# Sample attention: the values product in two fp32r parts, high and low probabilities side by side

**Trace summary.** One profiled execution on the slowest core, in us unless ns is written; L12 is line 12 of the kernel. 1 busy time (PEld: TensorE's weight loads), 2 busy tenths in 40 slices (PEclk: granted clock), 3 DMA queues, 4 the chain that ended last, 5 costly groups with the idle time before them and its releaser, 6 DMA issues.

```text
span 946.6 us, 13602 instructions; the slowest of 8 cores (942.0 to 946.6 us)
## 1 busy us (share of the span) xinstructions
PE 911.9 (96%) x5533; PEld 690.0 (73%) x5533; DVE 600.6 (63%) x624; ACT 547.0 (58%) x692; POOL 86.9 (9%) x132
## 2 busy tenths in 40 slices
PE   4899999999999999999999999999999999999996
PEld 4678988998889988888879756666666666656553
DVE  5885653443342333435252479999898898887886
ACT  5747643433232333424242479998888888777775
POOL 0000000000101110100100002220101001011111
PEclk9999999999999999999999999999999999999999
DMA  9699957388975255365476897999999999999992
GB/s 277 226 261 248 271 168 237 115 258 225 227 203 166 93 219 201 118 224 176 141 229 207 266 336 238 340 343 345 335 341 340 345 337 341 340 344 333 344 341 77
DMA packets 34227, 240.90 MB, mean 254 GB/s; under 512 B 5048, under 2 KB 5208, under 8 KB 8232
## 3 DMA queue, kind: packets, MB, share of 16 engines
q1 hardware_dynamic: 30692, 227.81, 74.8%
q0 software_dynamic: 3472, 12.21, 4.4%
HBM read 237.63 MB, written 19.12 MB: 271 GB/s over the span
## 4 chain that ended last, share of the span: by engine, by line
PE 77%; DMA 13%; DVE 6%; ACT 2%; issue 1%; SPq 1%; ACTq 0%; DVEq 0%
DMA w_raw<-in_w_up 7%; PE unit_b L508 5%; PE unit_a L508 5%; PE unit_b L509 5%; PE unit_b L510 5%; PE unit_a L509 5%; PE unit_a L510 5%; DMA w_raw<-in_w_down 4%; PE unit_a L487 3%; PE unit_a L488 3%; PE unit_a L489 3%; PE unit_b L487 3%; PE unit_b L488 3%; PE unit_b L489 3%; DVE w_low L1322 2%; DMA w_raw<-in_w_own 2%
## 5 line engine op out<-in xcount | busy, mean ns | idle before, releaser
L1322 DVE TENSOR_TENSOR w_low<-w_raw,w_high 128x1024 fp32r<-128x1024 f32 (+1 forms) x270 | 447.5, 1694 | 74.5 <-ACT w_high L976 74.4
L976 ACT ACTIVATE w_high<-w_raw 128x1024 fp32r<-128x1024 f32 (+1 forms) x270 | 377.4, 1434 | 192.8 <-PE unit_b L510 127.7
L508 PE MATMUL unit_a<-x_parts,w_high 128*128 128x260 f32 x400 | 114.7, 287 | 1.6 <-DVE w_low L1322 1.6
L508 PE MATMUL unit_b<-x_parts,w_high 128*128 128x258 f32 x400 | 115.3, 288 | 0.0
L509 PE MATMUL unit_a<-x_parts,w_high 128*128 128x260 f32 x400 | 113.6, 284 | 0.0
L509 PE MATMUL unit_b<-x_parts,w_high 128*128 128x258 f32 x400 | 113.6, 284 | 0.0
L510 PE MATMUL unit_a<-x_parts,w_low 128*128 128x260 f32 x400 | 113.0, 282 | 0.0
L510 PE MATMUL unit_b<-x_parts,w_low 128*128 128x258 f32 x400 | 112.3, 281 | 0.0
L1341 DVE TENSOR_TENSOR unit<-unit_b,inv_rms 128x258 f32<-128x258 f32 x27 | 11.5, 427 | 156.2 <-PE unit_b L510 156.1
L508 PEld LDWEIGHTS unit_a<-x_parts,w_high 128*128 128x128 f32 x400 | 75.6, 189 | 6.4 <-issue 5.1
L508 PEld LDWEIGHTS unit_b<-x_parts,w_high 128*128 128x128 f32 x400 | 75.2, 188 | 1.8 <-issue 1.6
(11 more groups left out here) (356 smaller groups left out, 1436.7 us busy)
## 6 DMA issues: line engine op xcount, KB each, us to landing
w_raw<-in_w_up SPq DMA_DIRECT2D x88, 1024.0 KB, 20.2
w_raw<-in_w_down SPq DMA_DIRECT2D x44, 1024.0 KB, 31.8
w_raw<-in_w_units SPq DMA_DIRECT2D x27, 1024.0 KB, 7.5
w_raw<-in_w_own SPq DMA_DIRECT2D x20, 1024.0 KB, 7.4
w_raw<-in_w_out SPq DMA_DIRECT2D x12, 1024.0 KB, 5.6
out_k_moved<-in_cache_k SPq DMA_DIRECT2D x14, 584.0 KB, 10.3
out_v_moved<-in_cache_v SPq DMA_DIRECT2D x14, 584.0 KB, 13.6
w_raw<-in_w_out_late SPq DMA_DIRECT2D x4, 1024.0 KB, 5.7
```

The costliest lines, as they stand in the source:

```text
L508: pe.matmul(out, WH[s][:, w], XH[:, k, t], start=k == 0, stop=False)
L976: act.activation(WH[part][:, n], RAW[slot][:, n], ACT.Copy).then_inc(hi_done, 2 // len(pieces(c)))
L1322: dve.tensor_tensor(WL[part][:, n], RAW[slot][:, n], WH[part][:, n].bitcast(F32), ALU.subtract).then_inc(lo_done, 2 // len(pieces(c)))
```

**Timings so far.**

| what | value |
|---|---|
| median of 3 runs | 950.21 us (950.05 to 955.82) |
| profiled execution | 948.4 us, its span 946.6 us |
| spans of the 8 cores | 942.0 to 946.6 us, mean granted clock 0.993 to 0.996 |
| PE busy | 911.9 us, 96% of the span |
| weight loads into PE (PEld) | 690.0 us, 73% |
| DVE, ACT, POOL busy | 600.6, 547.0 and 86.9 us |
| bytes moved by DMA | 240.90 MB |
| the chain that ended last | PE 77%, DMA 13%, DVE 6% |

**Computes.**

```python
def dilated_branch_sample(q, k_all, v_all, window, dil, slopes):
    ...
    s = jnp.einsum('bqhd,bqkhd->bhqk', q, kg) * (SWA_HD ** -0.5)
    s = s - slopes[:, None, None] * (dil * steps).astype(F32)
    s = jnp.where(valid, s, -jnp.inf)
    lse = jax.nn.logsumexp(s, axis=-1)
    o = jnp.einsum('bhqk,bqkhd->bqhd', jnp.exp(s - lse[..., None]), vg)
    return o, lse.transpose(0, 2, 1)
```

**Modification.** The sample's product with the cached values is made in fp32r parts. ACT writes the cached values' high part (`cache_v_high`), and DVE overwrites the values by their low part (`cache_v_low`). The transposed probabilities get a high part in 4 columns and a low part in 4 columns beside it, 8 columns of weights in all. Each of the 7 blocks is then multiplied twice: the 8 columns with the high values, and the 4 high columns with the low values. The result has 8 rows, which the turning product adds in pairs: it is now a plain product with `sample_sums` in place of a transpose. The row sums are wanted on 8 rows too, so a one-column product with `sample_twice` copies them, and DVE takes their reciprocals from the bank. The copy of the values stands on ACT ahead of the exponentials. The convolution loads move on POOL's queue from ahead of the heads to behind the last head's products, because the high values use their place in memory until then.

```diff
     KO, s = place("cache_k", [P, NOLD], s)
+    VL, _ = place("cache_v_low", [P, KB * HD], s, F32R)
     VO, s = place("cache_v", [P, KB * HD], s)
...
-    PTS, s = place("probs_sample_t", [P, KB + 1, NQ], s)
+    PTS, s = place("probs_sample_t", [P, KB, 2 * NQ], s, F32R)
+    PTO, s = place("probs_sample_own_t", [NT, NQ], s)
...
+    VH, r = place("cache_v_high", [P, KB * HD], o_q, F32R)
...
         def turn_probs(h):
...
+            pe.matmul(M1[0:2 * NQ, N - 1:N], TWICE, SM[0:NQ, 28:29], start=True, stop=True, skip_group_check=True)
...
         def mix_values(h):
-            pe.wait_ge(pt_read, 4 * (h + 1))
+            pe.wait_ge(pt_read, 3 * (h + 1))
...
-            pe.wait_ge(v_old_in, 16 * (h + 1))
+            pe.wait_ge(vo_low, h + 1)
+            pe.wait_ge(ps_low, h + 1)
...
-            out = T1[0:NQ, 2 * P:3 * P]
+            out = T1[0:2 * NQ, 2 * P:3 * P]
             for j in range(KB):
-                pe.matmul(out, PTS[:, j, :], VO[:, j * HD:(j + 1) * HD], start=j == 0, stop=False)
-            pe.matmul(out, PTS[0:NT, KB, :], VTO[:, :], start=False, stop=True).then_inc(pv_done, 1)
+                v = slice(j * HD, (j + 1) * HD)
+                pe.matmul(out, PTS[:, j, :], VH[:, v], start=j == 0, stop=j == KB - 1, skip_group_check=True)
+                pe.matmul(out[0:NQ, :], PTS[:, j, 0:NQ], VL[:, v], start=False, stop=False, skip_group_check=True)
+            pe.matmul(out[0:NQ, :], PTO[:, :], VTO[:, :], start=False, stop=True, skip_group_check=True).then_inc(pv_done, 1)
...
-            turn(T1[:, 3 * P + PQ:3 * P + NT], MROW[0:NQ, 1, :], NQ).then_inc(m_turned, 1)
+            pe.matmul(T1[:, 3 * P + PQ:3 * P + NT], MROW[0:2 * NQ, 1, :], SUMS, start=True, stop=True, skip_group_check=True).then_inc(m_turned, 1)
...
+        def values_high(h):
+            act.wait_ge(v_old_in, 16 * (h + 1))
+            if h:
+                act.wait_ge(pv_done, h)
+            act.activation(VH[:, :], VO[:, :], ACT.Copy).then_inc(vo_high, 1)
...
             if h >= 2:
                 mixed_high(h - 2)
+            values_high(h - 1)
             exps(h - 1)
...
         for n in split_at(OUT_C - 1) + split_at(OUT_C):
             hi(n)
+        values_high(HEADS - 1)
         exps(HEADS - 1)
...
+        def values_low(h):
+            dve.wait_ge(vo_high, h + 1)
+            dve.tensor_tensor(VL[:, :], VO[:, :], VH[:, :].bitcast(F32), ALU.subtract).then_inc(vo_low, 1)
+        def probs_low(h):
+            first = (1 + NBLK) * PQ
+            dve.wait_ge(ps_high, h + 1)
+            dve.wait_ge(pt_read, 3 * (h + 1))
+            dve.reciprocal(SM[0:2 * NQ, 29:30], M1[0:2 * NQ, N - 1:N]).then_inc(inv_done, 1)
+            dve.tensor_tensor(PTS[:, :, NQ:2 * NQ], M1[:, first:first + KB * NQ].rearrange("p (b q) -> p b q", b=KB), PTS[:, :, 0:NQ].bitcast(F32), ALU.subtract).then_inc(ps_low, 1)
...
             softmax_out(h - 1)
             unit_out(12 + 2 * h, 1)
+            values_low(h - 1)
...
+            probs_low(h - 1)
             unit_out(13 + 2 * h, 0)
...
         softmax_in(HEADS - 1)
+        values_low(HEADS - 1)
         for n in split_at(OUT_C - 1) + split_at(OUT_C):
             lo(n)
         softmax_out(HEADS - 1)
+        probs_low(HEADS - 1)
...
-        pool.wait_ge(qt_done, 2)
-        alone()
-        for dst, name in ((WC[:, :, :], "w_conv"), (BC[:, :], "b_conv"), (CIN[:, :, :], "conv_in")):
-            pool.dma_start(dst, A[name]).then_inc(conv_in, 16)
         for h in range(HEADS):
...
+        pool.wait_ge(pv_done, HEADS)
+        alone()
+        for dst, name in ((WC[:, :, :], "w_conv"), (BC[:, :], "b_conv"), (CIN[:, :, :], "conv_in")):
+            pool.dma_start(dst, A[name]).then_inc(conv_in, 16)
```

More of the change, by code:

```diff
@@ L171 @@
 CONSTANTS = (("tri", 112), ("own_sums", 216), ("own_groups", 8), ("own_causal", 72), ("ident", 128), ("row_masks", 8),
-             ("g_ffn", 16), ("g_gla", 8))
+             ("g_ffn", 16), ("g_gla", 8), ("sample_sums", 8), ("sample_twice", 8))
 class Order:
@@ L242, in build @@
     assert r <= o_q
+    VH, r = place("cache_v_high", [P, KB * HD], o_q, F32R)
+    assert r <= o
     WC, r = place("w_conv", [P, 3, 2 * FT], o_q)
@@ L321, in build @@
     IDENT, MASKS, GF, GG = NEWC[:, 0:128], NEWC[:, 128:136], NEWC[:, 136:152], NEWC[:, 152:160]
+    SUMS, TWICE = NEWC[0:2 * NQ, 160:164], NEWC[0:NQ, 168:176]
     ET, o = place("decay_total", [P, GH, 2], o)
@@ L384, in build @@
     oms_done, osqrt_done = sem("oms_done"), sem("osqrt_done")
+    vo_high, vo_low, ps_high, ps_low = [sem(n) for n in ("vo_high", "vo_low", "ps_high", "ps_low")]
     score_done, s_read, max_done, exp_done, inv_done = sem("score_done"), sem("s_read"), sem("max_done"), sem("exp_done"), sem("inv_done")
@@ L619, in turn_probs @@
             else:
-                pe.wait_ge(pt_read, 4 * h)
+                pe.wait_ge(pt_read, 3 * h)
+                pe.wait_ge(ps_low, h)
+            pe.matmul(M1[0:2 * NQ, N - 1:N], TWICE, SM[0:NQ, 28:29], start=True, stop=True, skip_group_check=True)
             turn(M1[0:PQ, 0:PQ], PR_[:, 0:PQ], PQ)
@@ L1008, in probs_out @@
             act.activation(PTP[:, 1:1 + NBLK, :], M1[0:BLK, PQ:first].rearrange("p (b q) -> p b q", b=NBLK), ACT.Copy).then_inc(pt_read, 1)
-            act.activation(PTS[:, 0:KB, :], M1[:, first:first + KB * NQ].rearrange("p (b q) -> p b q", b=KB), ACT.Copy).then_inc(pt_read, 1)
-            act.activation(PTS[0:NT, KB, :], M1[0:NT, first + KB * NQ:first + (KB + 1) * NQ], ACT.Copy).then_inc(pt_read, 1)
+            act.activation(PTS[:, :, 0:NQ], M1[:, first:first + KB * NQ].rearrange("p (b q) -> p b q", b=KB), ACT.Copy).then_inc(ps_high, 1)
+            act.activation(PTO[:, :], M1[0:NT, first + KB * NQ:first + (KB + 1) * NQ], ACT.Copy).then_inc(pt_read, 1)
+        def values_high(h):
[3 more added lines that the diff above has]
+            act.activation(VH[:, :], VO[:, :], ACT.Copy).then_inc(vo_high, 1)
         def mixed_rows(h):
@@ L1016, in mixed_rows @@
             act.activation(MROW[:, 0, :], T1[0:PQ, P:2 * P], ACT.Copy, scale=SM[0:PQ, 23:24]).then_inc(mrow_done, 1)
-            act.activation(MROW[0:NQ, 1, :], T1[0:NQ, 2 * P:3 * P], ACT.Copy, scale=SM[0:NQ, 29:30]).then_inc(mrow_done, 1)
+            act.activation(MROW[0:2 * NQ, 1, :], T1[0:2 * NQ, 2 * P:3 * P], ACT.Copy, scale=SM[0:2 * NQ, 29:30]).then_inc(mrow_done, 1)
         def mixed_high(h):
@@ L1373, in softmax_out @@
             dve.reciprocal(SM[0:PQ, 23:24], SM[0:PQ, 22:23]).then_inc(inv_done, 1)
-            dve.wait_ge(exp_done, 2 * h + 2)
-            dve.reciprocal(SM[0:NQ, 29:30], SM[0:NQ, 28:29]).then_inc(inv_done, 1)
+        def values_low(h):
[7 more added lines that the diff above has]
+            dve.tensor_tensor(PTS[:, :, NQ:2 * NQ], M1[:, first:first + KB * NQ].rearrange("p (b q) -> p b q", b=KB), PTS[:, :, 0:NQ].bitcast(F32), ALU.subtract).then_inc(ps_low, 1)
         def mixed_low(h):
@@ L1587, in _ @@
         softmax_out(HEADS - 2)
+        values_low(HEADS - 2)
+        probs_low(HEADS - 2)
         mixed_low(HEADS - 2)
@@ L1855, in _constants @@
         "row_masks": masks, "tri": r[:, None] > r[None, :],
-        "ident": np.eye(P),
+        "ident": np.eye(P), "sample_sums": np.concatenate([np.eye(NQ)] * 2), "sample_twice": np.concatenate([np.eye(NQ)] * 2, 1),
     }
```

**Effect.** The kernel now needs 0.98% more time.

The changed kernel takes 960.33 us (median of 4 runs, 957.95 to 961.66) beside 950.13 us for the kernel before (4 runs): a ratio of 1.0098, interval 1.0072 to 1.0125. On another chip, with 4 and 13 runs, the same two stood at 958.18 and 947.75, ratio 1.0104 (1.0090 to 1.0118). So the change makes the kernel 1% slower; I had forecast 958.0. The profiled execution took 957.95 us against my sum of 956.2. Its slowest core is core 7.

A forecast was written before the change was run, and what follows sets the result against it. PE was taken to bound attention and the DMA's weight stream the feed-forward after it. The sum 948.4 - 3.4 (PE) + 2.8 (head 0) + 5.2 (head 7) + 3.2 (clock) = 956.2, 958.0 on the median's scale; range 953 to 978 us.

The forecast's parts named there:

- The pace of the narrow fp32r product: PE's product of the sample's values with the cache: 62 ns per 128-column fp32r product, saving 0.66 us a head.
- The three rivals on it: A narrow fp32r product takes 219 ns (975.6 us, chance 0.32), 109 ns (963.3, 0.07) or 87 ns (960.8, 0.07).
- PE's net saving: PE in attention: faster products less the added small products save 0.42 us a head, 3.4 for eight.
- Heads 1 to 6, ACT and DVE: ACT's added copy (0.95 us) and DVE's subtraction (1.08) are hidden at these heads, and cached values land in time: no cost.
- Head 7's stall: PE waits 4.8 us for exponentials held behind the cached values' landing, 5.2 in all with the low probabilities.
- Head 0's stall: PE waits 2.8 us at turn_probs, as copy and exponentials follow the cached values' landing after 9.8 us.
- The clock: Half clock on PE behind the idles at heads 0 and 7 loses 1.6 us each, 3.2 together.
- The rival in which the clock does not fall: Stalls come at heads 0 and 7 but PE's clock stays full: 954.8 us, chance 0.08.
- The convolution loads: Moved on POOL's queue behind the last head's products, they fall where the DMA had room: cost nothing.
- Passing to the end: The feed-forward's full DMA stretch starts when attention is through, so a shift of attention shifts the end, in both directions.
- The rival on the other side: Cached values land in time at heads 0 and 7, no wait, only PE's saving left: 946.8 us, chance 0.09.
- this case: The forecast as summed, both stalls and the clock's fall included: 953 to 960 us with terms at their ends, chance 0.37.

The follow-up runs named there:

- both repairs: The changed kernel with the cached values' copies behind the exponentials and their loads issued earlier: 945.65 us, ratio 0.9976 to the kernel before (third chip).

**Why the prediction was right, and which terms were off.**

The direction, the two places and the way from the cached values' landing through ACT to PE held. One step was missed (the table load at head 0) and three terms were mis-sized: head 7's stall, the clock at head 0 and, less, PE's saving. Their errors largely cancelled, so it is partly luck that the total came out so near. Point by point:

- **The pace of the narrow fp32r product.** I took 62 ns, it is 59. The three rivals on it (219, 109 and 87 ns), with chances of 0.46 together, are out. The Trainium skill ("TensorE: Matmul & The Clock Gate", "Back-to-back issue gap") gives about 81 ns for such a stream. This trace does not agree, and the measurement decides: 59 ns over 14 and 58.5 over 28 products in a row, with weights of 4 and 8 columns.
- **PE's net saving.** Predicted 0.42 us a head, 3.4 in all. Measured in the middle part, six heads: 226.9 - 224.7 = 2.2, 0.37 each; over all, 264.4 - 261.4 = 3.0. The steps: mix_values gives 0.70, the doubling product takes back 0.12 to 0.13, the turn of the mixed rows 0.16 (0.46 us against 0.30). I had 0.24 for the last two together, sized by the small transposes; it is 0.29.
- **Heads 1 to 6, ACT and DVE.** At no cost, as forecast: the middle part is the same 224.7 us on all cores, and no wait is recorded there.
- **Head 7's stall, mis-sized.** Predicted 5.2 us, measured 2.7 ahead of turn_probs and 0.5 at the chunk behind it (PE waits for the last halves of w_low, as the step said): 3.2. I took the landing of 9.4 us from the kernel before; it was 7.6 here, and 7.4 to 8.8 on the other cores. With 1.8 us off the landing, 3.4 was to be expected. In the kernel before it was 9.0 to 10.2 on the eight cores; why it was shorter here stays open.
- **Head 0's stall, a step missed.** Predicted 2.8, measured 4.4, with the landing at 9.8 us exactly as taken. Of the 1.6 that are missing the table load is 1.28 us; the load was also issued 0.5 us later, counted from the first scores (5.3 us behind them, 4.8 before), and the two exponentials followed each other a little faster. I had looked at the exponentials of heads 3 and 7, where the table is already there, and not at the first one of the program.
- **The clock, mis-sized at head 0.** Predicted 1.6 each, from the earlier trace rows; measured 2.8 and 1.7 on core 7. There the longer idle time went with the longer stretch at 1.2 GHz, but not on every core (see the last section). The rival in which the clock does not fall was right for head 0 of cores 0 and 6 alone.
- **The sum on core 7.** Head 0: 4.4 + 2.8 - 0.4 = 6.8 against 6.3 measured. Head 7: 3.2 + 1.7 - 0.4 = 4.5 against 4.3. Outside attention two differences that no term covers went against each other: this core began its first scores at 283.8 us and core 3 before at 280.6, and its part behind attention was 2.2 us shorter. One candidate, not tested, is the half clock of the earlier trace rows: before, core 3 had it at the residual, and in the changed kernel no core does.
- **Cores differ.** I worked out one core. On core 0 PE idles for 1.9 us at head 0 and 3.0 at head 7, on core 7 for 4.4 and 2.7, and before the change no such difference existed in attention. In the mean of the cores the span grew by 8.8 us (943.7 to 952.5) and attention by 7.3; the slowest core's 9.6 is more, and its attention grew by 8.5.
- **The convolution loads** cost nothing, as forecast: landing within 5.8 us, no wait.
- **Passing to the end.** Held, in both directions: the idle stretch of the DMA moves with attention, and what follows attention keeps its length within 1 to 2 us.
- **The rival on the other side** (values land in time, 946.8) did not happen. Its price was about right: with both repairs the kernel stands at 0.9976 of before, 2.3 us below, and attention is 3.0 shorter, against the 3.4 of that rival.
- **The range.** Its upper end for this case, 960, follows from the ends of the terms. Its lower end of 953 does not: with both stalls and the clock at nothing the sum gives 946.8.

**What to carry to other kernels.**

When an operation that waits for a load is put ahead of others on an in-order engine, take the landing time of that load under the traffic of its place, and add all that stands behind the wait until another engine needs it, the table load included. Check the first and the last pass of a loop by themselves: six of eight passes were free here, and the two others turned a gain of 2 to 3 us into a loss of 10. Either repair took the whole stall away: issue the load earlier, or put the operation behind what others wait for.

**What I had not expected of the hardware.**

- The fp32r products with 4 or 8 columns of weights start 59 ns apart while each weight load lasts 88 ns (87, 88 and 91 ns, the least, the median and the most for the high values): the loads overlap one another.
- A table load on ACT took 1.28 us. The Trainium skill ("ScalarE: Activation LUTs", "What ACT_TABLE_LOAD costs") gives 1283 ns for the instruction, and this trace agrees.
- On core 7 an idle time of 4.4 us on PE was followed by 5.5 us of work at 1.2 GHz and one of 2.7 us by 3.4. On core 0, after 1.9 us idle at head 0, the mean granted clock of the 22 us around it stayed 1.00; at head 7, after 3.0 us idle, it was 0.50 from 542 to 545. On core 1 an idle time of 2.4 us at head 7 went with a granted clock of 0.76 from 541 to 555, twice as much half clock as after core 7's 2.7. So what an idle time costs in clock was not the same on all cores. Core 0's two places, then core 1's head 7:

```profile
290.00:312.00 22.00, 20.09 (x179) 19.40 (x179) 4.44 (x8) 7.78 (x16) 1.65 (x3) 1.00 0.37 119
...
542.00:545.00 3.00, 2.99 (x7) 1.71 (x8) 3.00 (x6) 2.04 (x5) 0.04 (x1) 0.50 0.76 241
...
541.00:555.00 14.00, 11.26 (x55) 7.22 (x54) 9.09 (x16) 5.91 (x13) 0.54 (x1) 0.76 0.71 249
```

- The load of 448 KB landed 7.7 to 10.2 us after its issue at head 0 and 7.4 to 8.8 at head 7, where the DMA was busy (0.87 and 0.78 of it on core 7), and 3.3 to 7.1 at the heads between. In the kernel before it spread as widely (7.8 to 10.3 at head 0) and every core's attention was the same. Once something waited for it, this spread and the half clock that went with it spread the cores' attention over 5.5 us.
